# Pooling mixer of a hierarchical MoE layer: bands applied to x first, the projection after it by channel groups, and ring units given up in another order

**Profiler page.** How to read it: one execution, slowest core, us unless ns; L and a number is a source line. 1 busy time by engine, 2 the same in 40 slices (tenths; PEclk the granted TensorE clock), 3 DMA queues, 4 the chain that set the end, 5 groups by cost and what they waited for, 6 DMA issues and landing times.

```text
span 343.2 us, 9551 instructions
## 1 busy us (share of the span) xinstructions
PE 302.2 (88%) x4283; PEld 246.4 (72%) x4283; DVE 88.5 (26%) x242; ACT 68.9 (20%) x153; POOL 43.9 (13%) x61
## 2 busy tenths in 40 slices
PE   0499995299999999999999999999999999998480
PEld 0288995179999999999999999999864454443120
DVE  0231456870020202020202020202021011102795
ACT  1253541101121212121212121211111111101241
POOL 4000011221020202020202020202021021101043
PEclk9999995569999999999999999999999999999787
DMA  7999999898999999999999999999999999994905
GB/s 245 402 418 424 419 423 419 347 329 312 346 388 347 419 369 417 376 422 363 419 368 419 371 421 364 414 363 420 369 417 372 371 404 389 422 388 170 407 14 238
DMA packets 21709, 126.16 MB, mean 368 GB/s; under 512 B 3099, under 2 KB 4139, under 8 KB 8864
## 3 DMA queue, kind: packets, MB, share of 16 engines
q1 hardware_dynamic: 17040, 111.94, 82.6%
q0 software_dynamic: 3904, 10.94, 9.1%
q10 hardware_dynamic: 720, 2.62, 2.2%
HBM read 118.42 MB, written 9.70 MB: 373 GB/s over the span
## 4 chain that ended last, share of the span: by engine, by line
PE 82%; DMA 8%; DVE 7%; issue 1%; ACT 1%; SPq 0%; POOL 0%; POOLq 0%; DVEq 0%; ACTq 0%
PE bank L1060 29%; PE bank L1057 18%; PE bank L1051 17%; DMA ring<-in_pool_w 4%; PE bank L951 4%; PE bank L1037 4%; PE bank L984 3%; DMA ring<-expert_parts 2%; PE bank L1045 2%; PE bank L966 2%; PE bank L967 2%; DVE h L909 1%; DVE h L917 1%; DVE h L922 1%; PE bank L976 1%; PE bank L1022 1%
## 5 line engine op out<-in xcount | busy, mean ns | idle before, releaser
L1060 PE MATMUL bank<-ring,x_in 128*32 128x128 f32 x960 | 110.0, 275 | 0.0
L1057 PE MATMUL bank<-ring,x_in 128*32 128x384 f32 x960 | 108.8, 492 | 0.0
L1060 PEld LDWEIGHTS bank<-ring,x_in 128*32 128x32 f32 x960 | 104.0, 111 | 0.3
L822 DVE COPY yrow<-bank 32x128 f32<-32x128 f32 (+2 forms) x46 | 18.5, 402 | 141.9 <-PE bank L1060 103.0
L1060 PE MATMUL bank<-ring,act_in 128*32 128x128 f32 x480 | 54.0, 273 | 0.0
L1057 PE MATMUL bank<-ring,act_in 128*32 128x384 f32 x480 | 53.4, 486 | 0.0
L1060 PEld LDWEIGHTS bank<-ring,act_in 128*32 128x32 f32 x480 | 52.4, 110 | 0.0
L1051 PE MATMUL bank<-ring,x_in 128*32 128x256 f32 x768 | 44.2, 380 | 0.0
L1057 PEld LDWEIGHTS bank<-ring,x_in 128*32 128x32 f32 x960 | 37.7, 111 | 3.1 <-issue 1.7
L1051 PEld LDWEIGHTS bank<-ring,x_in 128*32 128x32 f32 x768 | 24.4, 110 | 15.7 <-issue 1.6
L569 ACT ACTIVATE yrow<-bank 32x128 f32<-32x128 f32 (+2 forms) x46 | 16.6, 360 | 66.7 <-PE bank L1060 47.3
(11 more groups left out here) (132 smaller groups left out, 219.7 us busy)
## 6 DMA issues: line engine op xcount, KB each, us to landing
ring<-in_w_gate SPq DMA_DIRECT2D x32, 1024.0 KB, 10.0
ring<-in_w_up SPq DMA_DIRECT2D x32, 1024.0 KB, 11.2
ring<-in_w_down SPq DMA_DIRECT2D x32, 1024.0 KB, 11.6
ring<-expert_parts SPq DMA_DIRECT2D x4, 1024.0 KB, 9.4
h<-in_x ACTq DMA_DIRECT2D x4, 512.0 KB, 11.9
ring<-in_x_t SPq DMA_DIRECT2D x4, 512.0 KB, 15.8
normed_rows<-ring POOLq DMA_DIRECT2D x4, 512.0 KB, 10.0
out<-h SPq DMA_DIRECT2D x4, 512.0 KB, 2.6
```

Source lines behind the costliest of these rows:

```text
L822: ins = v.tensor_copy(yrow[rows_, e % 2, cols], src)
L1057: pe.matmul(dst[j * TILE:(j + 1) * TILE, 0:THREE], of_tile(j), w[:, 0:THREE], start=start, stop=stop)
L1060: last = pe.matmul(dst[CAP:P, j * QUARTER:(j + 1) * QUARTER], of_tile(j), w[:, THREE:HALF], start=start and j == 0, stop=stop, skip_group_ ...
```

**Starting point.**

| what | value |
|---|---|
| time, median of 3 runs | 344.85 us (344.4 to 345.06) |
| the profiled execution | 345.0 us, span 343.2 us |
| PE busy | 302.2 us (88%) |
| DVE busy | 88.5 us (26%) |
| ACT busy | 68.9 us (20%) |
| chain that ended last | PE 82%, DMA 8%, DVE 7% |
| DMA packets | 126.16 MB, mean 368 GB/s |

**Computes.**

```python
def rmsnorm(x, g):                                  # EPS = 1e-6
    return x * lax.rsqrt(jnp.mean(x * x, axis=-1, keepdims=True) + EPS) * g

def pool_mixer(xn, w_pool, scale):                  # windows 2, 4, 8, 16: one per group of 256 channels
    cs = jnp.pad(jnp.cumsum(xn, axis=1), ((0, 0), (1, 0), (0, 0)))
    for g, w in enumerate(POOL_WINDOWS):
        # trailing mean over min(t + 1, w) tokens, minus the token itself
        outs.append((upper - lower) / count[None, :, None] - xn[..., sl])
    y = jnp.einsum('bsgc,gcd->bsgd', jnp.stack(outs, axis=2), w_pool).reshape(B, S, D)
    return y * scale

h = x + pool_mixer(rmsnorm(x, mix_norm), pool_w, pool_scale)        # x: 1 x 512 x 1024, float32
h = h + hier_moe(rmsnorm(h, ffn_norm), ...)
    # router logits xt @ w_gr (4 groups) and xt @ w_er (16 experts); the best group, 2 experts in it;
    # each expert: (silu(xt @ w_gate) * (xt @ w_up)) @ w_down, 1024 -> 512 -> 1024, float32
out = rmsnorm(h, final_norm)
```

**Modification.** The bands now act on x itself: they are first multiplied by each row's inverse root mean square, and one matmul per token tile and 128 channels (144 columns, of which 16 reach into the next tile; 128 for the last) gives the pooled rows already transposed. They are copied to `pooled`, projected group by group (256 channels), added to x, and transposed group by group. The router runs with its 32 padded columns as the stationary side, four blocks of channels in four column groups, and a last matmul adds the four and turns them back. The stored rows carry no ffn_norm any more; it is applied when an expert's rows are copied out of PSUM. The second copy of x, the wide ffn_norm and the band to the previous tile are no longer loaded. The mixer's arrays lie in other units, and the loads into the units from 13 on wait until the rows are stored, those from 14 on until the first expert's rows are gathered. The diff is cut; what is left out are names of semaphores and tiles, the host's side, and the branch for tokens beyond an expert's places.

```diff
+        bands[:, BAND_FIRST, g, 0:P] = now / np.minimum(t + 1, w).astype(np.float32) - eye
+        bands[:, :, g, P:] = ((s - P > t - w) / np.float32(w))[:, None, 0:REACH]
...
+    c[:, STACK:STACK + ROUTER] = np.arange(P)[:, None] % ROUTER == np.arange(ROUTER)
...
-        WP, PSCALE, BAND, Z, XT, ROWS = 9, 10, 11, 12, 14, 16
...
+        SCALED, PSCALE, WP, XT, ROUTE, ROWS = 9, 11, 12, 13, 15, 16
+        both = ring[:, SCALED:SCALED + 2, :].rearrange("p u w -> p (u w)")
+        scaled = both[:, 0:NT * BAND_WIDTH].rearrange("p (i g t) -> p i g t", i=NT, g=len(WINDOWS))
+        band = both[:, NT * BAND_WIDTH:(NT + 2) * BAND_WIDTH].rearrange("p (n w) -> p n w", n=2)
+        pscale = ring[:, PSCALE, 0:D]
-        pscale = ring[:, PSCALE, 0:D]
-        band = ring[:, BAND, 0:BANDS * P].rearrange("p (n t) -> p n t", n=BANDS)
-        z = ring[:, Z:Z + 2, :].rearrange("p u w -> p (u w)").rearrange("p (i d) -> p i d", i=NT)
-        xT = ring[:, XT:XT + 2, :].rearrange("p u w -> p (u w)").rearrange("p (i j t) -> p i j t", i=NT, j=ND)
-        hT = xT
+        pooled = ring[:, XT:XT + 2, :].rearrange("p u w -> p (u w)").rearrange("p (j t) -> p j t", j=ND)
+        hT = pooled
+        wr = ring[:, ROUTE, 0:ND * ROUTER].rearrange("p (j n) -> p j n", j=ND)
+        logits_T = ring[:, ROUTE, ND * ROUTER:ND * ROUTER + T]
...
+            sp.dma_start(h[:, 0, :], x[0:P, :]).then_inc(x_loaded[0], 16)
+            sp.dma_start(band, bands.rearrange("p (n w) -> p n w", n=2)).then_inc(bands_loaded, 16)
+            sp.dma_start(h[:, 2, :], x[2 * P:3 * P, :]).then_inc(x_loaded[2], 16)
+            for a in range(2):
                 half = slice(a * (ND // 2), (a + 1) * (ND // 2))
                 sp.dma_start(wp[:, half, :], pool_w[2 * a:2 * a + 2].rearrange("g (c p) d -> p (g c) d", p=P))\
                     .then_inc(pool_w_loaded[a], 16)
-            def load_xT(i):
-                sp.dma_start(xT[:, i], x_t[:, i]).then_inc(xT_loaded[i], 16)
-            load_pool_w(0)
-            load_xT(0)
-            load_pool_w(1)
-            load_xT(1)
-            load_xT(2)
-            sp.dma_start(ring[:, BAND, 0:BANDS * P], bands).then_inc(bands_loaded, 16)
-            load_xT(3)
-            sp.dma_start(ffnb, ffn_norm.partition_broadcast(P)).then_inc(ffnb_loaded, 16)
...
             for u, (e, m, a) in enumerate(in_order):
                 s = u % UNITS
                 if u >= UNITS:
                     sp.wait_ge(used, u - UNITS + 1)
+                elif s == SCALED:
+                    sp.wait_ge(pooled_psum, ND)
+                elif s == PSCALE:
+                    sp.wait_ge(wp_ready, ND)
                 elif s == WP:
-                    sp.wait_ge(z_psum, NT)
-                elif s == BAND:
-                    sp.wait_ge(mix_done, NT)
+                    sp.wait_ge(mix_done, 2 * len(WINDOWS))
                 elif s == XT:
+                    sp.wait_ge(logits_T_psum, 1)
+                    sp.wait_ge(rows_stored, 16 * NT)
+                elif s == XT + 1:
                     sp.wait_ge(logits_done, 1)
-                elif s == ROWS:
-                    sp.wait_ge(rows_stored, 16 * NT)
+                    sp.wait_ge(gx_loaded[0], 16)
...
-            pool.dma_start(small[:, :], router).then_inc(small_loaded, 16)
+            pool.dma_start(small[:, :], vectors).then_inc(small_loaded, 16)
...
+            pool.dma_start(wr, router.rearrange("p (j n) -> p j n", j=ND)).then_inc(wr_loaded, 16)
...
+            for i in (1, 3):
+                actv.dma_start(h[:, i, :], x[i * P:(i + 1) * P, :]).then_inc(x_loaded[i], 16)
             actv.dma_start(pscale, pool_scale.partition_broadcast(P)).then_inc(pscale_loaded, 16)
-            for i in range(NT):
-                actv.dma_start(h[:, i, :], x[i * P:(i + 1) * P, :]).then_inc(x_loaded[i], 16)
...
-            def norm_z(i):
-                actv.wait_ge(z_psum, i + 1)
-                for b in range(2):
-                    actv.activation(z[:, i, b * HALF:(b + 1) * HALF], bank[2 * i + b][:, :], ACT.Copy,
-                                    scale=rstd[:, 0, i:i + 1]).then_inc(z_ready, 1)
...
+            def scale_bands(i):
+                actv.activation(scaled[:, i].rearrange("p g t -> p (g t)"), band[:, BAND_NOW, :], ACT.Copy,
+                                scale=rstd[:, 0, i:i + 1]).then_inc(scaled_ready[i], 1)
+            def copy_pooled(j):
+                actv.wait_ge(pooled_psum, j + 1)
+                actv.activation(pooled[:, j, :], bank[j][:, :], ACT.Copy).then_inc(pooled_ready[0], 1)
+            def copy_hT(j):
+                actv.wait_ge(hT_psum, j + 1)
+                actv.activation(hT[:, j, :], bank[j][:, :], ACT.Copy).then_inc(hT_ready[0], 1)
...
+            for i in range(2):
                 actv.wait_ge(x_loaded[i], 16)
-                square(0, i)
-            square_x(0)
-            square_x(1)
+                square(h[:, i, :], ss[:, 0, i:i + 1])
             square_root(1, 0, slice(0, 2))
-            square_x(2)
-            actv.wait_ge(rstd_ready, 1)
-            norm_z(0)
-            square_x(3)
+            for i in range(2, 4):
+                actv.wait_ge(x_loaded[i], 16)
+                square(h[:, i, :], ss[:, 0, i:i + 1])
             square_root(2, 0, slice(2, 4))
-            norm_z(1)
             actv.wait_ge(rstd_ready, 2)
-            norm_z(2)
-            norm_z(3)
+            actv.wait_ge(bands_loaded, 16)
+            scale_bands(2)
+            scale_bands(3)
             actv.wait_ge(consts_loaded, 16)
             actv.activation(count_by[:, :, :], cst[:, BEFORE * P:(ONES + 1) * P].rearrange("p (n t) -> p n t", n=2),
                             ACT.Copy).then_inc(count_by_ready, 1)
-            square_h(0)
+            for j in range(0, ND, CPG):
+                copy_pooled(j)
             copy_hT(0)
-            square_h(1)
-            square_root(3, 1, slice(0, 2))
-            copy_hT(1)
-            square_h(2)
+            for b in range(2):
+                square_h(0, 0, 2, b)
             copy_hT(2)
-            square_h(3)
-            square_root(4, 1, slice(2, 4))
-            copy_hT(3)
+            for b in range(2):
+                square_h(1, 2, 3, b)
+            copy_hT(4)
+            square_h(2, 3, 4, 0)
+            copy_hT(6)
+            square_h(2, 3, 4, 1)
+            square_root(3, 1, slice(0, NT))
+            actv.wait_ge(logits_T_psum, 1)
+            actv.activation(logits_T[:, 0:T // 2], bank[0][:, 0:T // 2], ACT.Copy).then_inc(logits_T_ready[0], 1)
+            actv.wait_ge(rstd_ready, 3)
+            for i in range(NT):
+                actv.activation(rows[:, i, :], h[:, i, :], ACT.Copy, scale=rstd[:, 1, i:i + 1]).then_inc(r_ready, 1)
             actv.wait_ge(diff_ready, 1)
             actv.activation(gtmp[:, 1], gtmp[:, 0], ACT.Exp).then_inc(exp_ready, 1)
...
-                actv.activation(x_in[:, e % 2, 0:4, 0:places(e)], bank_of_rows(2, e), ACT.Copy).then_inc(x_in_ready[0], 1)
+                for j in range(4):
+                    ins = actv.activation(x_in[:, e % 2, j, 0:places(e)], bank_of_rows(2, e)[:, j, :], ACT.Copy,
+                                          scale=ffnn[:, j:j + 1])
+                ins.then_inc(x_in_ready[0], 1)
...
                 ins.then_inc(done, 1)
                 v.wait_ge(done, steps[own])
+            sums_done = {0: 0, 1: 3 * NT, 2: 4 * NT}
...
                 inverse_mean(n, cols)
                 return newton_step(v, chain, turn, n, cols)
+            def scale_bands(i):
+                v.tensor_scalar(scaled[:, i].rearrange("p g t -> p (g t)"),
+                                band[:, BAND_NOW if i else BAND_FIRST, :], rstd[:, 0, i:i + 1], None, ALU.mult)\
+                    .then_inc(scaled_ready[i], 1)
+            def copy_pooled(j):
+                v.wait_ge(pooled_psum, j + 1)
+                v.tensor_copy(pooled[:, j, :], bank[j][:, :]).then_inc(pooled_ready[1], 1)
+            def copy_hT(j):
+                v.wait_ge(hT_psum, j + 1)
+                v.tensor_copy(hT[:, j, :], bank[j][:, :]).then_inc(hT_ready[1], 1)
+            def add_mixed(g):
+                for b in range(NT // 2):
+                    v.wait_ge(mix_done, 2 * g + b + 1)
+                    part_of_h = h[:, 2 * b:2 * b + 2, g * GC:(g + 1) * GC]
+                    v.tensor_tensor(part_of_h, bank[2 * g + b][:, :].rearrange("p (i d) -> p i d", i=2), part_of_h,
+                                    ALU.add).then_inc(h_ready, 1)
+            chain(rsqrt_mean(1, 0, slice(0, 2)))
+            v.sem_inc(rstd_ready, 1)
+            v.wait_ge(bands_loaded, 16)
+            scale_bands(0)
+            scale_bands(1)
+            rsqrt_mean(2, 0, slice(2, 4)).then_inc(rstd_ready, 1)
             v.wait_ge(small_loaded, 16)
             v.wait_ge(pscale_loaded, 16)
             for j in range(ND):
                 g = j // CPG
                 v.scalar_tensor_tensor(wp[:, j, :], wp[:, j, :], mixn[:, j:j + 1], pscale[:, g * GC:(g + 1) * GC],
```

(212 more changed lines are left out.)

61 lines of the change are left out of this document (27 added, 34 removed).

**Forecast.** Bound ahead of the experts by one chain: first loads, TensorE's mixer and router, VectorE's slots. 6.5 + 10 - 4.5 = 12 us at the logits, 11 us gained with a possibly late gather: 334 us, range 330.5 to 338.5.

**After the run.** Run time went down by 2.5%.

The changed kernel takes 336.35 us (335.98 to 337.29) against 344.96 us (344.4 to 346.45) for the kernel before in the same comparison: a ratio of 0.9748, 95% interval [0.9711, 0.9784]. It is 8.6 us faster. The profiled execution has a span of 334.6 us (343.2 before).

What follows compares the result with a forecast made beforehand.

Steps and rivals of the forecast that it cites:

- TensorE's work: Ahead of the experts, up to the logits: 6.5 + 10 - 4.5 = 12 us gained, logits end near 44.
- less work: TensorE's matmuls, projections, transposes and router up to the logits: 31 us where the old work was some 41.
- new waits: Ahead of the logits: about 4.5 us for copies of pooled tiles, last addition and hT copy, copy of the logits.
- the transposes: TensorE's transposes ahead of the router: unchanged at 6.9 us.
- TensorE at 10.5, 6.5 us earlier: Kernel start: x first in line lands two by about 7 us, so TensorE starts at 10.5, 6.5 us earlier.
- held loads as a risk only: Loads held until the gather leave the weight stream some 8 us behind; 2.7 MB no longer loaded give back 7.
- the first gather be a microsecond late: Before the first expert: rows stored only after all squares are known; first gather may land a microsecond late.
- Time won ahead of the experts should reach the end: During the experts TensorE is busy in nearly every slice and loads mostly wait for it, so earlier gains should last.
- a ScalarE that is 20% busy: During the experts: four scaled copies in place of one per expert lie on a ScalarE 20% busy.
- The other side: During the experts: stream can't catch up, TensorE waits for weights, 344.85 + 8 - 7, about 346 us; slower 0.05.

**Why the prediction was right, and where its reasons were not.**

**The time.** 334 us was forecast, range 330.5 to 338.5, faster. Measured were 336.35 us and a ratio of 0.9748 [0.9711, 0.9784]. The gain was 8.6 us, where 10.85 were forecast.

**The main cause.** The first expert starts 10.5 us earlier, at 60.85 us instead of 71.31, and TensorE is busy nearly without a break from there. That start is set by the later of two chains, and the change shortened both. One is TensorE's work up to the logits and the choice of slots behind it: the last unbroken stretch before the logits took 38.8 us (17.22 to 56.02), and the same stretch now takes 25.9 (17.96 to 43.87), 1.3 of them short waits. The other is the DMA engines, which must bring the normed rows to DRAM and gather the first expert's from there. They move 416 to 443 GB/s from 15 to 52 us; 2.76 MB less is moved in all (126.16 to 123.40 MB), and loads that would compete with the store and the gather are held. The rows were stored at 65.0 us before, only 1.3 us ahead of the slots, and are at 54.8 now: the last store starts 6.5 us earlier (47.24 against 53.76 us) and takes 7.5 us in place of 11.2. Each part undone alone loses more than half of the gain of 8.6 us, or all of it: with 7.8 us of pooling matmuls put back the kernel took 341.22 us, with the old router 341.61, with 2.1 MB loaded once more 341.73, and with the loads no longer held 346.78, no better than the kernel before (344.96). Holding the loads in the kernel before, alone, gave 345.24 us, nothing. The old router cost more here than in the kernel before, 11.65 us against 9.0, so its share is less than its 5.3 us.

**TensorE's work: right in its total.** The prediction took 12 us for the logits, near 44 us, as 6.5 (an earlier start) + 10 (less work) - 4.5 (new waits). They came 12.15 us earlier, at 43.87, but in the stretch that sets them the parts are others: it starts 0.74 us later and is 12.9 shorter, new waits included. Of the band matmuls, 28 of 0.43 us (12.04 us) stood in the stretch before; now 16 of 0.249 us do (3.98 us), since the pooling of tiles 0 and 1 is done ahead of it. Of the projections 28 stood in it and took 14.09 us; all 32 do now and take 13.8. The router's own work was 9.0 us in three pieces; now 4.6 us pass from the last transpose to the logits, waits included. That is 8.1 + 0.3 + 4.4 = 12.8 us. That the two sums meet within 0.2 us is in part luck.

**A term mis-sized on both sides: the transposes.** The prediction put them at 6.9 us in the old and the new work. They took 3.5 us before and take 3.5 now (eight in 0.87 us), so the old stretch was 38.8 us and not some 41. The error drops out of the difference of 10 us, not out of the sum from the start: 10.5 + 31 + 4.5 is 46 us, 2 later than the 44 that was written down and measured.

**The step that was right only by its total: "TensorE at 10.5, 6.5 us earlier".** TensorE did start at 10.11 us. But that is not 6.5 us off the chain: it did the pooling of two tiles by 16.5 us and then waited 1.44 us for the other two, whose x landed at 12.5 us and had to be squared first. The unbroken stretch began at 17.96 us, 0.74 later than before. The early start was worth the 16 matmuls done in it, some 4 us of full-rate work, and one thing more: TensorE opens at half rate in both kernels (last section), and that opening now falls on these 16 matmuls, while before it took 2.05 us of the stretch (14.09 us for 28 projections of 0.43). The allowance of 4.5 us for new waits was more than they took: 1.44 us for x, 0.79 and 0.47 for the two copies of the logits.

**The step that failed: held loads as a risk only.** The change lets some weight loads wait until the rows are stored or the first gather has landed. The prediction spoke of that only as what could leave the weight stream 8 us behind, and let the first gather be a microsecond late for another reason, that rows are stored only after all squares. In fact the held loads are needed: without them the last store of rows takes 14.89 us in place of 7.53 and the gather 8.72 in place of 5.14, TensorE waits 12.7 us, and the time is 10.4 us longer. As the kernel stands, logits to first transposes take 17.0 us (15.3 before), 1.7 of them TensorE's wait for the gather.

**"Time won ahead of the experts should reach the end": mostly.** 10.46 us were won at the first expert's transposes, 8.6 at the end. 0.64 us went into the way from the first transposes to the first expert matmul (1.38 us before, 2.02 now), where ScalarE now copies in four scaled pieces, 1.04 us where one copy took 0.49: a ScalarE that is 20% busy still stands on the path once. 0.2 us went over the experts, and 1.0 us into what follows the last results that go to DRAM, 0.8 of it in their store.

**The other side, a weight stream that can't catch up (346 us).** It did not happen, but the edge is near. TensorE never waits for weights in the changed kernel, but the last store of results already takes 4.17 us instead of 3.36. With one more load held until the gather, the first expert started 1.4 us earlier still, and the kernel took 337.65 us, no less than the 336.35 of the changed kernel: TensorE then waited 1.1 us for weights and the last store took 6.53 us.

**What to carry to other kernels.**

Where two chains meet at one start, here matmuls and slots on one side, stores and a gather on the other, price both: in this kernel held loads alone gave nothing, the shorter matmul chain without them gave nothing either, and work or bytes put back on either side cost about 5 us. A small transfer on the path shared the DMA engines with the prefetches outstanding by packets and not by need (155 packets of loads beside 154 of stores in 4 us), so the prefetches that are read much later are the ones to hold until it has landed. Hold no more of them than that: one more held megabyte made the last store of results 2.4 us longer here.

**What the runs showed of the hardware that was not expected.**

**The clock fell under full work.** With the old router put back, each matmul of 20 columns behind a weight load of 128, TensorE was busy 2.00 of 2.00 us from 42 to 44 us and again from 44 to 46, and the granted clock went from 1.00 (2.4 GHz) over 0.67 to 0.50 (1.2 GHz). The 32 matmuls took 11.65 us; in the kernel before, the first 8 of them took 1.70 us at the full clock and the last 16 took 5.59, mostly at half (granted clock 0.74 from 51 to 52 us, 0.50 from 52 on). The new router has done its matmuls on h at 41.3 us; there the clock falls too (0.86 from 44 to 46 us, 0.50 from 46 on), but with TensorE nearly idle. What brings it down while TensorE is busy stays open.

**The first matmuls ran at half rate under a clock shown as full.** These lines are from the timeline of the kernel after; both are 16 matmuls (32 records) of nearly the same width. Below them are two windows of the same kernel for that line (busy us with records of the matmuls and of the weight loads, granted clock, DMA share, GB/s):

```profile
10.11 6.42 PE L994 MATMUL bank<-ring,h 128*128 128x144 f32 x32 [10.11 <-DVE ring L660]
17.96 3.98 PE L994 MATMUL bank<-ring,h 128*128 128x144 f32 x32 [1.44 <-ACT ring L513]
```

```profile
13.00:14.00 1.00, 1.00 (x6) 1.00 (x6) 1.00 1.00 315
19.00:20.00 1.00, 1.00 (x11) 1.00 (x10) 1.00 1.07 451
```

The windows show a granted clock of 1.00 from the start of the span. Yet the first 16 matmuls took 0.40 us each on average and the next 0.249. The records of the first group begin 0.24 us apart up to 14.6 us and 0.12 apart behind that, as in the second group, so the rate doubled in the middle of the group. The kernel before does the same later: its projections begin 0.43 us apart, by record, up to 20.8 us and 0.21 apart behind that. The Trainium skill, "TensorE: Matmul & The Clock Gate", section "What's actually happening", puts an idle array at 1.2 GHz until it has been busy for a time. The halved rate agrees; the clock column, which stays at 1.00 from the start of the span, does not show it.

**After idling, the clock came back at different times.** From the first transposes the granted clock stayed at 0.50 for some 5 us in the changed kernel (0.55 in the window from 65 to 66 us) and for nearly 7 us with the loads not held (71.82 us to a window of 0.61 from 78 to 79 us). Two microseconds more at half the clock would cost one; from the first transposes to the last results that go to DRAM that kernel took 239.65 us and the changed one 238.71.
